# The first block in two groups of tokens, tile 0 first, with the rest between the expert rows

## The chip, the core and the metric

The kernel runs on one core of one Trainium2 chip. The metric is the time of one execution on the device in microseconds (us), of which the median of three runs is 2443.96 (2443.93 to 2444.59). The engines are named as in the profile: PE (TensorE matmul) and PEld (its weight load), DVE (VectorE), ACT (ScalarE), POOL (GpSimd), SP (SyncE, which here issues the loads of weights).

## What is computed

512 tokens of width 1024 pass through two blocks. The first is a mixer of two causal convolutions, then 512 x 8 x 16 experts that are looked up by key; the second is a feed-forward, an attention block and another feed-forward. Only the first block's front part is changed. Its reference, cut:

```python
hn = rms_norm(h, norm_mix_g)                      # h: 16 meta tokens, then 512 tokens
xv, bg, cg, ga, gg = split(hn @ w_in)             # each 512 wide
y_sc = bg * causal_depthwise_conv(cg * xv, sc_w)                  # 3 taps   ("sc", "bg")
u = causal_depthwise_conv(ga * sigmoid(gg), cf_w) + cf_b          # 31 taps  ("cf")
y_cf = silu(layer_norm(u, ln_g, ln_b))
h = h + concat(rms_norm(y_sc), rms_norm(y_cf)) @ w_out            # ("wout")
hn = rms_norm(h, norm_ffn_g)
q = hn @ w_q                                       # 8 heads ("wq"); scores against sub-keys
idx, gates = route(q)                              # 8 heads x 16 experts for each token
out = sum_k gates_k * gelu(u[idx_k] . hn) * v[idx_k]              # rows of peer_u, peer_v
h = rms_norm(h + out)
```

## The kernel before

**Tiles and stages.** The 512 tokens are four tiles of 128. The channels of the convolutions are four groups (`ct`) of 128. Weights come from HBM as chunks of 128 partitions x 2048 f32 (1 MB), in the order of the list `ORDER` (line 64), through a ring of three buffers `raw`; SP waits, in that order, until the chunk three places earlier is used. The first 14 chunks (cf, sc, bg, wout) are split: ACT copies each half chunk into a rounded form (`rounded`, line 1839) and DVE subtracts to get the rest (`split`, line 1103), 28 halves on each engine; a product is then three single-pass matmuls (`mm3`, line 598). Other products of this stage are plain f32, which PE runs as two passes.

**The first block, all tokens at once.** PE multiplies each chunk with the 528 tokens (`by_channel`, line 619), in two widths of 264; ACT takes the gate or the value out of the bank and DVE multiplies; the 31 taps of cf run on DVE, 30 of them as 512-wide operations for each of four `ct`, 120 in all (`conv`, line 1136). Then come the norms of the two halves, the product with `wout`, the residual, the norm (`row_out`, line 1669), its transposes, and the calls of the queries (`CALLS`, line 167): call c multiplies one head's query weights and the keys. The first two calls are for tile 0 alone, calls 2 to 7 for all tiles, and calls 8 and 9 load heads 0 and 1 a second time for tiles 1 to 3.

**The expert rows.** When tile 0's head 0 is routed (`route`, line 1708, on DVE), a loop over 512 rows begins; row i is expert slot i % 128 of tile i // 128. POOL gathers row i (line 2448: 1 MB, 128 tokens x 8 KB) into buffer i % 7 once row i - 7 is used. DVE multiplies it with the tile (`dot`, line 1744), ACT makes the weight (`weigh`) and, for rows in `ON_PE` (line 116), a diagonal matrix; PE then adds the row into banks 4 to 7 (`add_row`, line 754), two products of 512 columns in four passes; for the others DVE adds it (line 1750). Before row 128 every fourth row is DVE's, rows 128 to 263 are all PE's, and from row 264 on nearly all are DVE's. The remaining query calls run between rows 0 and 127, a sixteenth of a call at each row on PE. Routes run on DVE, one per 16 rows up to row 127, then two.

From row 264 on the second block's first half runs between the rows, at times that `clock(row)` (line 101) gives by the row's number, and after the last row the second half ends the kernel, on PE.

Of the kernel before, what the change touches and what calls it, by code (L numbers as in the profile page):

```python
# [7 lines left out]
P = 128  # L8
F = mybir.dt.float32
# [42 lines left out]
def chain_order(p):  # L52


    def ffn(f, d):
# [11 lines left out]
SPLIT_NAMES = ("cf", "sc", "bg", "wout")  # L67
# [3 lines left out]
def is_split(key):  # L71


    return key[0] in SPLIT_NAMES or key[0] in SPLIT_LATE and key[2] == "B"

# [15 lines left out]
EARLY = sum(c.key[0] in SPLIT_NAMES for c in SPLITS)  # L91
# [24 lines left out]
ON_PE = [i < HALF + 8 and not (i < 128 and i % 4 == 3) or LAST_ON_PE <= i < PAIRS - 2 for i in range(PAIRS)]  # L116
# [6 lines left out]
ROUTE_AT = [2 if _n < 8 else 0 for _n in range(32)]  # L123
# [43 lines left out]
CALLS = [(0, 0, 1), (1, 0, 1)] + [(h, 0, NT) for h in range(2, 8)] + [(0, 1, NT), (1, 1, NT)]  # L167
CALL_KEYS = [("wq", h) for h in range(8)] + [("wr", h) for h in range(2)]
CALL_OF = {(h, t): c for c, (h, a, b) in enumerate(CALLS) for t in range(a, b)}


def plan_banks():
    p = Plan()
    for stage, n in (("norm0", 10), ("cf", 16), ("sc", 16), ("bg", 4)):
        p.ring(stage, n)
    p.add("y_sc", [0, 1, 4, 5])
    p.add("ms_sc", [6])
    p.add("y_sc", [2, 3, 7, 0])
    p.add("mean", [1])
    p.add("var", [1])  # L180
    p.add("ms_cf", [6, 7])
    p.add("y_cf", [4, 5, 2, 3, 6, 7, 4, 5])
    p.add("hn", [0, 1])
    for c, (h, a, b) in enumerate(CALLS):
        p.add("q", [0, 1])
        p.add("S", [2, 3])
        if c == 0:
            p.add("hn", [0, 1, 2, 3, 0, 1])
# [42 lines left out]
def chunk_ends():  # L231
# [3 lines left out]
    for key, _ in ORDER:  # L235
        name, c, p = (*key, "")[:3]
        if name in ("cf", "sc"):
            ends[key] = (name, 4 * c + 3)
        elif name == "bg":
            ends[key] = (name, 2 * c + 1)  # L240
        elif name in ("wq", "wr"):
            ends[key] = ("q", 2 * CALL_KEYS.index(key) + 1)
        elif name in ("f1", "f2"):
# [9 lines left out]
        elif name == "gate":  # L253
            ends[key] = ("gate" + p, c)
        elif name == "br":
            ends[key] = ("br" + p, 4 * c + 3)
        elif name == "wo" and c % 2 == 1:
            ends[key] = ("wo" + p, 2 * (c // 2) + 1)
        elif name == "wout":
            ends[key] = ("y_cf", 6 + c // 2) if c % 2 else ("y_sc", 4 * (c // 2) + 3)  # L260
        else:
            mids += 1
            ends[key] = mids
# [29 lines left out]
def program(nc, x, meta, wts, uv, rows, cols, pos, ident, tri, mask, out):  # L293
    with ExitStack() as ctx:
# [56 lines left out]
        n_hi, n_lo = sem("norm_rounded"), sem("norm_split")  # L351
        padded, first_tap, taps_done = sem("padded"), sem("first_tap"), sem("conv_done")
        sq_wide, rt_wide, silu_cf = sem("wide_squared"), sem("wide_root"), sem("cf_silu")
        cen, nrm, y_rs = sem("cf_centred"), sem("y_scaled"), sem("y_rate")
        y_hi, y_lo = sem("y_rounded"), sem("y_split")
        sc_done = sem("sc_done")
# [26 lines left out]
        hbufs += [ar(f"early{i}", 17968 + 4096 * i, 4096, R).rearrange("p (s n) -> p s n", s=2) for i in range(2)]  # L383
        nss, nqs, nrs = small(25), small(25), small(25)
        hrs = small(4)
        h0 = ar("h0", 17952, 1024)
        XT = ar("xt", 0, 8448, R).rearrange("p (s k t) -> p s k t", s=2, k=8)
        YT = ar("yt", 17968, 8192, R).rearrange("p (s k t) -> p s k t", s=2, k=8)
        upad = ar("upad", 8448, 4 * 558).rearrange("p (c t) -> p c t", c=4)
        zpad = ar("zpad", 10680, 4 * 530).rearrange("p (c t) -> p c t", c=4)  # L390
        acc = ar("acc", 12800, 2048).rearrange("p (c t) -> p c t", c=4)
        ysc = ar("ysc", 14848, 2048).rearrange("p (c t) -> p c t", c=4)
        tmpw = [ar(f"tmpw{i}", a, 528) for i, a in enumerate((16896, 17424))]
        hs = [ar(f"hs{i}", a, 1024) for i, a in enumerate((18976, 20000))]
        etmp = [ar(f"etmp{i}", a, 512) for i, a in enumerate((21024, 21536))]
        sqb0 = ar("sq0", 22048, 1024)
        wide = [ar(f"wide{i}", 26160 + 512 * i, 512) for i in range(8)]
        rstd = ar("rstd", 16896, 512)
        yms, yrs, warm = small(8), small(8), small(1)
        assert 26160 + 4096 <= LOW  # L400
# [4 lines left out]
        HT = ar("ht", CHAIN + 4096, 4096).rearrange("p (k t) -> p k t", k=8)  # L405
        QT = [ar(f"qt{i}", CHAIN + 8192 + 1024 * i, 1024).rearrange("p (s t) -> p s t", s=2) for i in range(2)]
        kbuf = ar("keys", CHAIN + 2048, 2048)
        kv_ = kbuf.rearrange("p (g n) -> p g n", g=16)
        scr = ar("scr", CHAIN + 10240, 1024)
        diag = [ar(f"diag{i}", CHAIN + 11264 + 128 * i, 128) for i in range(8)]  # L410
        assert CHAIN + 12288 <= PAIR - 8192
# [77 lines left out]
        def half(s):  # L489

            return hbufs[s % 4 if s < 8 else s % 2]

        def half_was(s):

            return s - 4 if s < 10 else s - 2
# [37 lines left out]
        def after(key):  # L533

            s = W[key].s
            return s + 2 if s is not None and EARLY <= s < len(SPLITS) - 2 else None
# [11 lines left out]


        def loads(e):  # L550
# [13 lines left out]
            e.dma_start(colt[:], cols).then_inc(const_in, 16)  # L564
            for t in range(1, NT):
# [2023 lines left out]
```

## Time and profile before

| what | us |
|---|---|
| median of three runs | 2443.96 |
| profiled execution, span from first to last instruction | 2440.3 |
| until the first gather of an expert row | 243.1 |
| first to last gather issued | 243.1 to 1807.0 |
| busy in the span: PE, DVE, ACT, POOL | 2117.7, 1829.9, 1180.3, 751.1 |

The profile is one execution. A busy PE includes the drain of its pipeline, so PE's price of an operation is best read from a stage that it fills. A line can be a helper's: nearly all of ACT's work is recorded at line 1837, PE's at line 596, and DVE's two-operand operations at lines 1073 and 1079. Idle time of an engine matters only where it is the last to be ready.

### The profile page before, as it was taken

How to read it: one execution, taken by the hardware profiler on the slowest of the kernel's cores; microseconds unless marked ns; L12 is line 12 of the kernel's file. 1: busy time of each engine (PE TensorE's matmuls, PEld its weight loads, DVE VectorE, ACT ScalarE, POOL GpSimd, SP SyncE). 2: the span in 40 equal slices, each digit the busy share in tenths (PEclk: the TensorE clock that was granted, in tenths of full speed). 3: DMA queues.
4: the chain of work that ended last, by engine and by line, in shares of the span. 5: the costliest groups of instructions: out<-in, count | busy, mean ns of one | idle time of the engine just before them, and what ended most of it. 6: DMA issues, size and time to landing. Idle time of an engine off the chain costs nothing. (4 is left out here: it accounts for less than half of the span.)

```text
span 2440.3 us, 28668 instructions
## 1 busy us (share of the span) xinstructions
PE 2117.7 (87%) x9528; PEld 1505.2 (62%) x9528; DVE 1829.9 (75%) x3369; ACT 1180.3 (48%) x3781; POOL 751.1 (31%) x634
## 2 busy tenths in 40 slices
PE   6987898897777776999784688699989999999999
PEld 6966444343222223885343467388539988898997
DVE  6985686777988888989889988866675656656664
ACT  5213556555666665343455555433344446445443
POOL 0000445445554554233456544433320001100000
PEclk9988899999999998999896679799999999999999
DMA  5211999999999999999999999999986444224454
GB/s 200 86 52 52 377 417 414 422 404 421 419 421 421 416 420 369 390 405 420 417 402 368 377 406 420 416 403 420 421 343 207 177 175 161 75 99 156 177 187 138
DMA packets 107460, 760.89 MB, mean 312 GB/s; under 512 B 12064, under 2 KB 12832, under 8 KB 16432
## 3 DMA queue, kind: packets, MB, share of 16 engines
q0 software_dynamic: 73728, 536.90, 53.9%
q1 hardware_dynamic: 33584, 222.15, 23.9%
q8 instruction: 76, 1.25, 0.2%
q14 instruction: 72, 0.59, 0.1%
HBM read 756.91 MB, written 2.10 MB: 311 GB/s over the span
## 5 line engine op out<-in xcount | busy, mean ns | idle before, releaser
L2448 POOL DMA_INDIRECT pair<-in_uv,idx x512 | 639.6, 1249 | 850.3 <-DVE resid L1079 519.5
L1837 ACT ACTIVATE smalls<-smalls 128x1 f32<-128x1 f32 (+1 forms) x2058 | 540.1, 286 | 640.5 <-DVE smalls L1747 622.3
L1747 DVE CUSTOM_DVE_ANT_0 pair<-pair,hn 128x1024 f32<-128x1024 f32 x512 | 624.2, 1221 | 179.8 <-DMA pair<-in_uv,idx 178.4
L596 PE MATMUL bank<-pair,diag 128*128 128x512 f32 x928 | 452.3, 619 | 124.5 <-ACT diag L1837 124.3
L596 PEld LDWEIGHTS bank<-pair,diag 128*128 128x128 f32 x928 | 167.3, 192 | 389.9 <-ACT diag L1837 243.9
L596 PE MATMUL bank<-ft,raw 128*128 128x256 f32 x1664 | 375.4, 389 | 11.9 <-DVE ft L1073 11.9
L596 PEld LDWEIGHTS bank<-ft,raw 128*128 128x128 f32 x1664 | 324.6, 196 | 58.7 <-issue 12.7
L1079 DVE SCALAR_TENSOR_TENSOR resid<-pair,smalls,resid 128x1024 f32<-128x1024 f32 x275 | 352.4, 1281 | 0.6 <-ACT smalls L1837 0.6
L1073 DVE TENSOR_TENSOR half<-raw,half 128x1024 fp32r<-128x1024 f32 (+1 forms) x204 | 235.6, 1194 | 124.6 <-ACT half L1837 123.2
L1837 ACT ACTIVATE half<-raw 128x1024 fp32r<-128x1024 f32 (+1 forms) x204 | 199.5, 1026 | 128.9 <-PE bank L596 128.8
L596 PE MATMUL bank<-ft_hi,half 128*128 128x256 f32 x960 | 178.4, 287 | 1.5 <-DVE ft_early L1073 1.5
L596 PEld LDWEIGHTS bank<-ft_hi,half 128*128 128x128 f32 x960 | 151.3, 192 | 1.9 <-issue 1.8
L596 PE MATMUL bank<-raw,hidden 128*128 128x512 f32 x352 | 151.7, 592 | 0.1
L1837 ACT ACTIVATE smalls<-smalls,gat 128x1 f32<-128x1 f32 x512 | 143.3, 280 | 0.0
L596 PE MATMUL bank<-ft_late_hi,half 128*128 128x256 f32 x704 | 127.5, 284 | 2.3 <-DVE ft_late_lo L1073 2.3
L596 PE MATMUL bank<-ht,raw 128*128 128x512 f32 (+2 forms) x320 | 126.0, 538 | 0.7 <-ACT ht L1837 0.7
L2372 POOL TENSOR_TENSOR smalls<-smalls,mh 128x1 f32<-128x1 f32 (+1 forms) x21 | 15.8, 758 | 342.0 <-DVE smalls L1076 341.7
L596 PEld LDWEIGHTS bank<-raw,hidden 128*128 128x128 f32 x352 | 66.8, 190 | 83.8 <-issue 82.3
L596 PE MATMUL bank<-half,hidden_hi 128*128 128x512 f32 x352 | 110.8, 395 | 1.6 <-DVE half L1073 1.6
L596 PEld LDWEIGHTS bank<-ft_late_hi,half 128*128 128x128 f32 x704 | 109.5, 190 | 2.6 <-issue 2.5
L1837 ACT ACTIVATE diag<-idt,smalls 128x128 f32<-128x128 f32 x232 | 93.2, 402 | 21.4 <-ACT smalls L1837 0.4
L596 PE MATMUL bank<-ft_early,half 128*128 128x256 f32 x352 | 101.0, 287 | 0.0
(288 smaller groups left out, 2966.2 us busy)
## 6 DMA issues: line engine op xcount, KB each, us to landing
raw<-in_wts SPq DMA_DIRECT2D x196, 1024.0 KB
pair<-in_uv,idx POOLq DMA_INDIRECT x512
raw<-in_wts SPq DMA_DIRECT2D x10, 512.0 KB
raw<-in_wts SPq DMA_DIRECT2D x4, 720.0 KB
resid<-in_x SPq DMA_DIRECT2D x4, 512.0 KB, 6.3
out<-resid SPq DMA_DIRECT2D x8, 256.0 KB, 5.7
raw<-in_wts SPq DMA_DIRECT2D x2, 768.0 KB
rowt<-in_rows SPq DMA_DIRECT2D x1, 1076.0 KB, 12.6
```

The lines of the kernel that those rows point to most:

```text
L596: return e.matmul(o, a, b, start=start, stop=stop)
L1073: return e.tensor_tensor(o, a, b, op)
L1079: return e.scalar_tensor_tensor(out=o, in0=a, scalar=s, in1=b, op0=op0, op1=op1)
L1747: e.tensor_tensor_reduce(b[:, 0:1024], b[:, 0:1024], HN[i // 128], 1.0, 0.0, ALU.mult, ALU.add, actv[:, i % 8:i % 8 + 1]).then_inc(dotted, 1)
L1837: return e.activation(o, i, f, **kw)
L2372: e.tensor_tensor(nrs[0:n, c:c + 1], nqs[0:n, c:c + 1], mh[0:n, 0:1], ALU.pow).then_inc(n_rs, 1)
L2448: e.indirect_dma_start(pair[i % NPAIR], None, uv, bass.IndirectOffsetOnAxis(ap=idx[:, n % SLOTS, k:k + 1], axis=0)).then_inc(pairs_in[i % ...
```

## The change

1. **Two groups.** The first block runs for group 0 (the 16 meta tokens and tile 0: 144 columns, 128 of output) ahead of the row loop, and for group 1 (tiles 1 to 3: 384 columns) mostly between rows 0 and 104. The paced lists `other_steps` on PE, DVE, ACT and POOL hold the number of the row at which each step of group 1 is issued.
2. **No splitting here.** cf, sc, bg and wout are used as plain f32 (two passes a product); `rounded` and `split` are left to the second block.
3. **Loads.** For group 0 the chunks cf 0 to 3, sc 3, bg 0 and bg 1 go to the seven row buffers (`FIRST`), sc 0 to 2 through the ring, wout 0 to 3 to buffers of their own, and the keys are loaded early. Chunks cf 0 and cf 1 are used for group 1 ahead of the rows, from the same buffers. For group 1, cf 2 and cf 3, sc 0 to 3, bg 0 and 1 and wout 0 to 3 are loaded a second time through the ring (`REST_KEYS`), as are all eight query chunks: 16 calls, eight for tile 0 and eight for tiles 1 to 3. Gathers 0 to 6 wait until the early chunk in their buffer is used (`chunk_left`).
4. **Taps.** Group 0's 120 taps are 128 wide and go round among the channel groups; group 1's are 384 wide, of which DVE issues 1.55 a row from row 3 on.
5. **Which rows are on PE.** Up to row 175 rows 0 to 4, rows 91 to 98 and every sixth row are DVE's; of the first 264 rows 223 are on PE (before: 232).

The core of the diff:

```diff
-ORDER = ([(("cf", i), 2048) for i in range(4)] + [(("sc", i), 2048) for i in range(4)]
-         + [(("bg", i), 2048) for i in range(2)] + [(("wout", i), 2048) for i in (0, 2, 1, 3)]
-         + [(("wq", i), 2048) for i in range(8)] + [(("wr", i), 2048) for i in range(2)] + chain_order("A") + chain_order("B"))
+REST_KEYS = ([("wq", 0, 0), ("wq", 1, 0), ("cf", 2, 1), ("wq", 2, 0), ("cf", 3, 1), ("sc", 0, 1), ("sc", 1, 1), ("wq", 3, 0), ("sc", 2, 1), ("sc", 3, 1),
+              ("wq", 4, 0), ("bg", 0, 1), ("bg", 1, 1), ("wq", 5, 0), ("wout", 0, 1), ("wout", 2, 1), ("wq", 6, 0),
+              ("wq", 7, 0), ("wout", 1, 1), ("wout", 3, 1)] + [("wq", h, 1) for h in range(8)])
+ORDER = ([(("sc", i, 0), 2048) for i in range(3)] + [(k, 2048) for k in REST_KEYS] + chain_order("A") + chain_order("B"))
...
-ON_PE = [i < HALF + 8 and not (i < 128 and i % 4 == 3) or LAST_ON_PE <= i < PAIRS - 2 for i in range(PAIRS)]
+ON_PE = [(i >= 5 and not 91 <= i < 99 and i % 6 != 5 if i < 176 else i < HALF + 8) or LAST_ON_PE <= i < PAIRS - 2
+         for i in range(PAIRS)]
...
+CALLS = [(h, 0, 1) for h in range(8)] + [(h, 1, NT) for h in range(8)]
+CALL_AT = {c: (16 * (c - 2), 1) for c in range(2, 8)}
+CALL_AT.update({c: (110 + 8.5 * (c - 9), 1) for c in range(9, 16)})
+CALL_AT[8] = (104, 2)
...
+        def chunk_left(e, i):
+            stage, n = (("sc0", 3), ("bg0", 0), ("bg0", 1), ("cf1", 1), ("cf1", 3), ("cf0", 2), ("cf0", 3))[i]
+            e.wait_ge(full[B[stage, n].bank], B[stage, n].nth)
...
+            for c in range(4):
+                first_tile("cf", c)
+            for c in range(4):
+                first_tile("sc", c)
+                if c < 3:
+                    row_in(c + 2)
+            for c in range(2):
+                first_tile("bg", c)
+            other_cf = cf_other(0)
+            run(other_cf, 4)
...
+            def other_steps():
+                for j, (name, c) in enumerate([("cf", 2), ("cf", 3)] + [("sc", c) for c in range(4)] + [("bg", c) for c in range(2)]):
+                    yield 6.6 * j
+                    yield from other_tiles(name, c, ring((name, c, 1), 8), 6.6 * j)
+                yield 58
+                tile_squares(1, "ms_sc", 7)
+                for h in range(2):
+                    for i in range(3):
+                        yield 61 + 3 * (3 * h + i)
+                        e.wait_ge(gained, 6)
+                        y_part(1, "ysc", 3 * h + i, i, ring(("wout", 2 * h, 1), 4), 0)
+                yield 84
+                e.wait_ge(taps_done, 8)
+                colsum(1, "mean", YB[1][:, 4:8])
+                yield 87
+                e.wait_ge(sq_wide, 8)
+                colsum(1, "var", WIDE[1])
+                yield 92
+                tile_squares(1, "ms_cf", 9)
...
             for i in range(LAST_ON_PE):
-                if i % 16 == 0:
-                    steps = scores_in_steps(i // 16 + 2) if i < 128 else iter(())
                 if ON_PE[i]:
                     add_row(i)
-                next(steps, None)
+                others.until(i)
+                asked.until(i)
...
+                    others.until(i)
+                    if i in (12, 19):
+                        taps.append(late_taps[i // 19])
+                    if taps and i >= 3:
+                        due = min(120, int(1.55 * (i - 2)))
+                        pump(due - tapped_in)
+                        tapped_in = due
```

The first of the added loops is PE's for group 0, `other_steps` as shown is PE's for group 1, and the last lines are DVE's, behind the dot of row i, the addition of row i - 2 and four steps of a route. The other tiles' banks are 6 and 7 in turn, which ACT (gate, value) and DVE (the product) empty. On DVE group 1's steps are due at rows 9 to 49 (gates, sc taps, bg), 59 to 78 (adds of the sc part), 85 (centring), 88 to 90 (root and scaling) and 93 to 103 (adds of the cf part, norm); on ACT Silu is due at row 91, and the transposes of tiles 1 to 3 on PE at rows 99 to 103.

## Rows read from the trace of the kernel before

**Rows 1.** The page: 40 equal slices of the span, granted clock and DMA share in tenths.

```profile
PEclk9988899999999998999896679799999999999999
DMA  5211999999999999999999999999986444224454
```

**Rows 2.** Windows by stage: window, length, busy of each engine (count), PEclk, DMA share, GB/s.

```profile
0.00:243.00 243.00, 202.14 (x1228) 180.03 (x1228) 181.96 (x278) 82.29 (x122) 6.89 (x14) 0.93 0.27 98
243.00:590.00 347.00, 303.99 (x797) 145.97 (x798) 253.35 (x534) 201.05 (x782) 166.78 (x148) 0.94 1.00 407
590.00:915.00 325.00, 245.34 (x512) 87.68 (x511) 281.71 (x753) 203.30 (x816) 174.29 (x147) 1.00 1.01 419
915.00:1810.00 895.00, 755.74 (x2807) 533.05 (x2806) 735.04 (x1231) 403.23 (x1581) 378.38 (x308) 0.89 0.99 403
1810.00:2440.00 630.00, 610.48 (x4188) 558.44 (x4188) 377.83 (x577) 290.43 (x482) 24.77 (x19) 0.99 0.44 156
```

**Rows 3.** Windows of the gathers' line alone: POOL busy (gathers), PEclk, DMA share, GB/s.

```profile
243.00:915.00 672.00, 317.73 (x258) 0.97 1.00 413
```

**Rows 4.** Groups by form, 0 to 243 us: count | busy, mean ns | idle before.

```profile
L1079 DVE SCALAR_TENSOR_TENSOR acc<-upad,colt,acc 128x512 f32<-128x512 f32 x120 | 89.9, 751 | 3.7
...
L1073 DVE TENSOR_TENSOR half<-raw,half 128x1024 fp32r<-128x1024 f32 x20 | 23.6, 1220 | 2.0 <-ACT half L1837 2.0
...
L1837 ACT ACTIVATE half<-raw 128x1024 fp32r<-128x1024 f32 x20 | 20.0, 1046 | 38.0 <-PE bank L596 38.0
...
L596 PE MATMUL bank<-xt,half 128*128 128x264 f32 x384 | 52.3, 302 | 9.1 <-DVE xt L1073 9.1
...
L1837 ACT ACT_TABLE_LOAD x5 | 6.4, 1283 | 0.8 <-PEq L2579 0.7
...
L1237 DVE RECIPROCAL rstd<-rstd 128x512 f32<-128x512 f32 x1 | 3.4, 3353 | 0.7 <-ACT rstd L1837 0.7
...
L1837 ACT ACTIVATE acc<-acc,colt 128x512 f32<-128x512 f32 x4 | 3.2, 807 | 2.6 <-DVE acc L1073 2.6
...
L1073 DVE TENSOR_TENSOR zpad<-bank,tmpw 128x264 f32<-128x264 f32 x8 | 3.1, 425 | 0.0
...
L1073 DVE TENSOR_TENSOR acc<-acc,rstd 128x512 f32<-128x512 f32 x4 | 2.7, 687 | 0.0
```

**Rows 5.** Timeline, 218 to 250 us: start, duration, engine, line, operation.

```profile
218.88 1.28 DVE L1079 SCALAR_TENSOR_TENSOR hn<-resid,smalls,rowt 128x1024 f32<-128x1024 f32 x1 [0.67 <-POOL smalls L2372]
...
223.75 5.45 PE L596 MATMUL bank<-ht,raw 128*128 128x128 f32 x32
...
232.84 0.29 DVE L1683 MAX8 vals<-scores 128x8 f32<-128x128 f32 x1 [3.01 <-ACT scores L1837]
...
241.97 0.17 DVE L1079 SCALAR_TENSOR_TENSOR idx<-ef 128x16 uint32<-128x16 f32 x1
...
243.09 1.16 POOL L2448 DMA_INDIRECT pair<-in_uv,idx  x1 [14.58 <-DVE idx L1079]
...
249.77 1.22 DVE L1747 CUSTOM_DVE_ANT_0 pair<-pair,hn 128x1024 f32<-128x1024 f32 x1
```

**Rows 6.** Groups by form, 290 to 590 us, in the row loop.

```profile
L1747 DVE CUSTOM_DVE_ANT_0 pair<-pair,hn 128x1024 f32<-128x1024 f32 x112 | 136.4, 1223 | 75.6 <-DMA pair<-in_uv,idx 75.2
...
L1079 DVE SCALAR_TENSOR_TENSOR resid<-pair,smalls,resid 128x1024 f32<-128x1024 f32 x28 | 35.9, 1281 | 0.0
```

**Rows 7.** Timeline of two dots in a row on DVE.

```profile
275.97 1.22 DVE L1747 CUSTOM_DVE_ANT_0 pair<-pair,hn 128x1024 f32<-128x1024 f32 x1
...
277.11 1.23 DVE L1747 CUSTOM_DVE_ANT_0 pair<-pair,hn 128x1024 f32<-128x1024 f32 x1
```

**Rows 8.** Groups by form on PE, 1000 to 1100 us: passes of 256 columns.

```profile
L596 PE MATMUL bank<-ft,raw 128*128 128x256 f32 x465 | 100.5, 379 | 0.0
```

**Rows 9.** Windows of 4 us, PE alone: PE busy (passes), PEclk, DMA share, GB/s.

```profile
472.00:476.00 4.00, 2.27 (x3) 0.63 1.02 424
476.00:480.00 4.00, 4.00 (x6) 0.51 1.02 424
```

More of the change, by code:

```diff
@@ new lines, in cf_other, with run, tile_squares @@
+            def cf_other(c):
+                if c == 0:
+                    for n in range(4, 10):
+                        taken(e, "norm0", n)
+                return other_tiles("cf", c, chunk_of("cf", c))
+            def run(steps, n=99):
+                for _ in range(n):
+                    if next(steps, None) is None:
+                        break
+            def tile_squares(g, stage, nth):
+                o, done = fresh(stage + str(g), 0)
+                e.wait_ge(sq_wide, nth)
+                for i in range(OUT[g] // P):
+                    for ct in range(4):
+                        ins = mm(o[:, i:i + 1], WIDE[g][:, ct, i * P:(i + 1) * P], onest[:, 0:1], ct == 0, ct == 3)
+                ins.then_inc(done, 1)
@@ L754, in add_row, with calls @@
+            def calls():
+                for c in range(2, len(CALLS)):
+                    yield from scores_in_steps(c)
             def add_row(i):
@@ new lines, in y_mean @@
+            def y_mean(stage, a, b_):
+                o, out_ = filled(e, stage, 0)
+                ts(yms[:, a:b_], o[:, 0:b_ - a], 1.0, EPS, ALU.mult, ALU.add).then_inc(out_, 1)
+            for ct in range(4):
+                u_made(0, ct)
+                taps.append(conv(0, "cf", ct, ct + 1))
+                if ct == 1:
+                    for i in range(2, 5):
+                        mean_of(0, i)
+                pump((9, 8, 11, 60)[ct])
+            for ct in range(4):
+                z_made(0, ct)
@@ new lines, in rooted, with silu_made @@
+            def rooted(g):
+                act(warm, warm, ACT.Sqrt).then_inc(s_step, ss.up())
+                taken(e, f"var{g}", 0)
+                act(RSTD[g], RSTD[g], ACT.Sqrt).then_inc(rt_wide, 1)
+                e.wait_ge(s_step, ss.n)
+                act(warm, warm, ACT.Silu).then_inc(s_step, ss.up())
+            def silu_made(g):
+                e.wait_ge(nrm, g + 1)
+                for ct in range(4):
+                    act(YB[g][:, 4 + ct, :], YB[g][:, 4 + ct, :], ACT.Silu, scale=col("ln_g", ct),
+                        bias=col("ln_b", ct)).then_inc(silu_cf, 1)
@@ L2437, in pool @@
             e.wait_ge(padded, 4)
-            for h in range(2):
-                filled(e, "y_cf", 6 + h)
-            first = Paced(chain("A"))
+            first, others = Paced(chain("A")), Paced(other_steps())
             for i in range(PAIRS):
```

865 lines of the change are left out of this document (481 added, 384 removed).

## Prediction

> **What bounds the kernel now.** I read the page's slices first [rows 1], then the five stages as windows [rows 2], then the gathers alone [rows 3]. Until 243 us no row of experts is gathered: DMA is 0.27 busy, PE 202 of 243 us, DVE 182, and the gathers of the row loop have not begun. From 243 to 915 us the DMA share is 1.00 to 1.01 and PE and DVE are below it (PE 304 of 347 us, DVE 253 of 347, then 245 and 282 of 325) [rows 2]: this stage is bound by DMA, and the dot of a row waits 75.2 of its 75.6 us of idle time for its gather [rows 6]. 915 to 1810 us holds the other rows beside the second block's first half (0.99), and 1810 to 2440 is PE alone, 610 of 630 us [rows 2]. The change edits work ahead of row 264 only; what follows is paced by the row's number, so a shift of row 264 moves the end by as much. The gathers before 915 us are 258, in 672 us [rows 3]; I call 243 us the start S and 672 us the length R of these rows. The time is then 2444 + (S' - 243) + (R' - 672), made against the profiled 2440.3 us; the median of the runs shown, 2443.96, is 3.7 us above that span, and I keep that distance.
>
> **Removed ahead of the rows.** Three quarters of the first block's tokens, and the splitting of 14 weight chunks: 28 halves at 1.22 us on DVE and 1.05 on ACT, of which [rows 4] shows the larger form, x20. A product was three single passes (a pass of 264 columns in the form x384 [rows 4]); now it is two passes of plain f32. Such a pass of 256 columns is 100.5 us / 465 = 0.215 us [rows 8], so I take 0.43 for 512 columns, 0.32 for 384, 0.12 for 144 and 0.11 for 128. With the splitting gone nothing of ACT or DVE stands between a chunk's landing and its product.
>
> **S', the start of the rows.** Tile 0's rows are normed as before, but its second row goes out one square earlier; I put its first product at 11.4 us. Then PE has ten chunks of 32 passes: 10 x 3.9 = 39 us, and three groups of eight transposes in between, 3.3 us: 54 us. DVE has 120 taps of 128 columns. DVE's price by width, from 264 columns at 0.425 us and 512 at 0.687 [rows 4], is 0.15 us + 0.00106 per column, so a tap of 128 is about 0.30 us where one of 512 was 0.75 [rows 4]: 36 us, and some 5 us for the rest. They begin when the first chunk is multiplied and its sigmoid made, at 20 us, and end at 62. The tail to tile 0's normed row is serial: sums for mean and variance with a 3.4 us product queued between them (5.2), epsilon, root and its table of 1.28 (2.0), reciprocal and scaling (1.7; the reciprocal is 3.35 us at 512 columns), Silu at 0.35 for each of four (0.81 at 512 columns), square and gain (2.6 together), mean square (0.9), two products of 3.4 (6.8), add, square, rate and row (4.0): 23 us, so 85; the durations they are scaled from are in [rows 4]. Before, from that row (218.88 + 1.28) to the first gather took 22.9 us [rows 5], with a product for tile 2 inside; without it I take 19. That is 104; for hand-overs between engines I add 3. **S' = 107 us**, bounds 98 and 120.
>
> **R', what is added between the rows.** 24 chunks are loaded after the start (before: 6), the eight of the queries twice. 18 more at 2.5 us (a gather or chunk of 1.05 MB at 419 GB/s [rows 2]) are 45 us of the DMA that bounds this stage: R' is at least 717. Nothing hides that.
> This far DMA alone. Rows 0 to 84 also carry the other three tiles, so I add each engine:
> - DVE: 85 dots at 1.14 us (start to start [rows 7]) 97; 19 rows added on DVE at 1.28 [rows 6] 24; 5.6 routes at 9.3 (232.84 to 242.14 [rows 5]) 52; 120 taps of 384 columns at 0.6 (between 0.55 by the price above and 0.61 from the 512-wide tap) 72; gates, values, adds 14. Sum 259.
> - PE: 66 rows of four passes, 1.72 each, 114; eight chunks of 32 passes of 384, 82; six products of 512 columns and four steps, 21; 5.3 query calls at about 6 (5.45 for 32 passes [rows 5], and keys) 32; a mean 3. Sum 252.
> - DMA: 85 rows and 14 chunks at 2.5: 248.
> Three engines within 5%. Each waits in order for the others: DVE at a gate's drain for PE, PE at a fresh bank for DVE, ACT's weights of the next row behind a fill. The seven row buffers let one run ahead by seven rows, which was enough for DMA at 1.00 beside PE at 0.88 [rows 2], but now no engine has slack to make a wait up. I take 270, bounds 259 and 310.
> Rows 85 to 104 hold a serial chain (mean, centre, square, variance, root, scale, Silu, product, norm). DVE: 19 dots 22, 10 adds 13, routes 11, wide steps 14: 60 us. Five hand-overs let it wait. Each costs a row of ACT and PE, 3 to 5 us, since the awaited step stands behind that row's own work on its engine; PE's, ACT's and POOL's next rows are queued behind. I take 20: 80 us, bounds 65 and 110.
> Rows 105 to 264: 154 rows and 10 chunks at 2.5: 410, less the seven rows landed while DVE waited, 17. To row 176 PE has 60 rows (103) and eight calls of three tiles (88): 191 us, against 200 of DMA. Where PE had gaps its clock fell to 0.51 to 0.63 [rows 9]; for such a fall after row 98, with little slack, I add 10. With the first landing (6.7 us from issue to dot [rows 5]): 7 + 270 + 80 + 410 - 17 + 10 = **760 us**, 88 more than now.
>
> **Smaller edits.** SP's ring of three slots is passed in the order of use; I followed it by rows, and only the chunk of the fourth query call comes close: freed at row 14 and wanted at row 16, 6 us for 2.5 to 5 us of transfer, so nothing, or at most 3 us. Four w_out loads, seven early chunks and keys move to SP's head: 19 MB by 52 us at the 419 GB/s of [rows 2], needed from 56 on for w_out and 88 for keys, hidden. Nine fewer rows on PE cost DVE nine times 1.28 and are counted. Gathers 0 to 6 wait for early chunks in their buffers; the last of these is read just after the first query call, some 10 us ahead. ACT: 201 us for half of the 258 rows [rows 2, 3], 1.6 us a row, and some 50 us in all beside 350: no bound.
>
> **Sum.** S' - 243 = -136; R' - 672 = +88; together -48: **2396 us**.
> On transfers the Trainium skill speaks against the change: "DMA: Bandwidth & Descriptors", Specifications, puts the memory's limit for a core near 358 GB/s. By that a chunk would be an estimated 2.9 us, the 18 chunks 53 us, and the forecast 2404. The trace differs: 419 GB/s over 325 us [rows 2].
>
> **Rivals.**
> *DMA alone sets it.* The seven buffers swallow every wait, and R' is 717: -136 + 45, 2353 us. For it: the old stage held DMA at 1.00 with PE 304 of 347 us busy [rows 2]. Against it: DVE's sum is above DMA's in rows 0 to 84. Chance 0.15.
> *In-order waits eat the start (slower).* If the first 104 rows take over 398 us (3.8 us a row, where I have 350, 3.4), the gain is gone. Its place is the shared two banks of the other tiles: PE may not fill until DVE and ACT have drained, these stand behind their own rows, and at three full engines a wait of 0.8 us in each row does it. At 4.2 us a row it gives 2396 + 87 = 2483. For it: the three sums within 5%; DVE was 0.73 busy and PE 0.88 in the old stage [rows 2]. Chance 0.16.
> *The start comes later.* If tile 0's products run at the lower clock (as in [rows 9]) and 39 us become 78, S' is about 142 and the time 2431. Against it: PE is fed without a gap from 11 us on. Chance 0.10.
> *They cancel.* Later start and slower rows by halves: within 5 us of 2444, about what a measurement of this kernel can tell from no change. Chance 0.07.
>
> **How the numbers follow.** The forecast has 0.52. Faster by over 0.2% are it, the first and the third rival: 0.77; within 0.2%: 0.07; slower: 0.16. For the range I take S' and R' to their bounds: 98 and 717 give 2344, and 120 with 270 to 310 and 80 to 110 gives 2479; leaving a tenth at each side, 2350 to 2455.
>
> **What would show it.** First gather near 107 us: right for S'; if late, look at the last tap (62 us) and at tile 0's normed row (85). Gathers per 50 us: now 19 (258 in 672 us [rows 3]); I expect 15 to 16 until row 85, 12 around rows 85 to 104, then 18 to 20. DMA share about 0.92 in rows 0 to 84 and a dip below 0.8 near rows 85 to 104: right; 1.00 throughout would be the first rival. DVE and PE over 0.9 busy in rows 0 to 84. PE idle for DVE, or DVE for PE's banks, by more than 60 us before row 104 would be the second. From row 264 on every stage should last as now; a difference there would make the prediction wrong in a way that no sum here holds.

## The result and the profile after

The changed kernel takes **2423.53 us** (median of four runs, 2421.65 to 2425.88) where the kernel before takes 2444.28 on the same chip (2443.93 to 2446.69): a ratio of 0.9913, interval 0.9899 to 0.9927. It is 20.8 us faster. The forecast was 2396, 48 us faster. The sign was right, and so was the place where the change could lose; the size was not.

The page's slices of after, to be read against [rows 1]: granted clock, DMA share, and what DMA moved, each slice 60.6 us long.

```profile
PEclk9989988899999999999895698799989999999999
DMA  9399978799999999999999999999985544224554
GB/s 374 129 366 358 391 301 311 294 349 408 415 403 421 422 421 375 394 408 421 409 399 367 382 410 421 416 399 419 421 329 204 179 178 146 88 88 157 183 183 139
```

Gathers now run from the second slice on. But from the third slice to the ninth, 121 to 545 us, the bytes stand at 294 to 391 GB/s, where the first 347 us of rows of the kernel before had 407 [rows 2]. To see which rows pay, I cut the trace where the forecast cut it, at the first gather (105.1 us) and at the dots of rows 85, 105 and 258 on VectorE (416.9, 498.3 and 912.9 us; in the kernel before they are at 483.5, 539.0 and 929.9 us). Columns: window, length, busy time of PE, PEld, DVE, ACT and POOL with counts, granted clock of TensorE (1.00 is its upper level), DMA share, GB/s.

```profile
105.10:416.90 311.80, 259.78 (x782) 138.27 (x780) 241.38 (x507) 144.06 (x552) 117.65 (x103) 0.91 0.89 347
416.90:498.30 81.40, 59.85 (x166) 30.28 (x165) 62.88 (x114) 42.33 (x137) 29.17 (x26) 0.85 0.82 307
498.30:912.90 414.60, 358.25 (x927) 160.94 (x926) 337.94 (x867) 252.93 (x1003) 212.04 (x176) 1.00 1.00 409
```

The step of the forecast and what it became:

| step | forecast, us | measured, us |
|---|---|---|
| S', first gather | 107 | 105.1 |
| first gather to the dot of row 85 | 7 + 270 | 311.8 |
| rows 85 to 104 | 80 | 81.4 |
| rows 105 to 258, with 10 for the clock | 420 | 414.6 |
| less: gather 258 ahead of its dot | 17 | 12.9 |
| R', gather 0 to gather 258 | 760 | 794.9 |

The same two gathers are 673.7 us apart in the kernel before, so R' grew by 121.2 us instead of 88, and the start came 138.0 us earlier; together -16.8, and the spans differ by -17.4 (2422.9 against 2440.3). What follows lasts as before: gather 258 comes 16.8 us earlier and the end 17.4. The result lies 27.5 us above the forecast: R' adds 34.9; the start takes off 1.9, the 672 us that I had read as R 1.7, the median's distance from the span 3.1 (0.6 us now, 3.7 before), and the rest 0.6. **The miss lies between the first gather and row 85, +34.8 us.** There no engine is full: in 311.8 us PE is busy 259.8 and DVE 241.4, and the DMA share is 0.89. Windows of 25 us show where (the same columns).

```profile
100.00:125.00 25.00, 14.27 (x81) 10.71 (x79) 14.67 (x37) 8.59 (x31) 11.46 (x11) 0.87 0.84 335
125.00:150.00 25.00, 12.52 (x32) 6.52 (x33) 23.31 (x45) 10.86 (x38) 8.04 (x7) 0.65 0.77 285
150.00:175.00 25.00, 24.37 (x69) 12.46 (x69) 18.89 (x36) 16.33 (x61) 11.86 (x10) 1.00 1.01 422
...
325.00:350.00 25.00, 18.50 (x43) 8.22 (x42) 11.82 (x26) 7.34 (x29) 5.65 (x5) 0.89 0.72 262
350.00:375.00 25.00, 21.71 (x60) 11.07 (x58) 19.61 (x47) 7.49 (x30) 6.54 (x6) 0.86 0.78 294
375.00:400.00 25.00, 19.82 (x40) 8.25 (x40) 13.10 (x23) 9.88 (x41) 8.03 (x8) 0.86 0.66 236
...
425.00:450.00 25.00, 13.79 (x36) 6.97 (x36) 16.63 (x23) 16.40 (x47) 5.77 (x6) 0.80 0.74 283
450.00:475.00 25.00, 23.92 (x66) 12.38 (x67) 16.02 (x25) 12.91 (x45) 7.87 (x9) 0.86 0.76 275
```

From 150 to 300 us TensorE has hardly a gap. There is a hole at the first rows (100 to 150) and one from 325 to 400, gathers 67 to 83, in which PE, DVE and DMA all fall together. Nothing is overloaded there; they wait for each other. Who waits for whom from 320 to 400 us (total, times, longest):

```profile
ACT smalls L1982 <- DVE smalls L1837: 44.9, 14, 8.1
POOL pair L2654 <- PE bank L645: 33.7, 14, 4.7
DVE resid L1170 <- PE bank L645: 30.0, 6, 6.8
...
PE bank L645 <- ACT diag L1982: 17.8, 6, 3.6
...
POOL pair L2654 <- DVE resid L1170: 18.0, 2, 9.7
```

VectorE waits 30.0 us in six waits of up to 6.8 us for a bank of TensorE, to add into `resid`. These are the six additions of w_out's first half for tiles 1 to 3. The timeline of one (start, duration, engine, line, operation; in brackets the idle time before it and what ended it):

```profile
337.32 1.22 DVE L1837 CUSTOM_DVE_ANT_0 pair<-pair,hn 128x1024 f32<-128x1024 f32 x1
...
341.66 3.60 PE L645 MATMUL bank<-raw,y 128*128 128x512 f32 x8
...
345.36 0.75 DVE L1170 SCALAR_TENSOR_TENSOR resid<-bank,smalls,resid 128x512 f32<-128x512 f32 x1 [6.82 <-PE bank L645]
...
346.56 1.22 DVE L1837 CUSTOM_DVE_ANT_0 pair<-pair,hn 128x1024 f32<-128x1024 f32 x1
...
347.81 0.29 ACT L1982 ACTIVATE smalls<-smalls 128x1 f32<-128x1 f32 x2 [8.06 <-DVE smalls L1837]
...
349.54 2.58 PE L645 MATMUL bank<-pair,diag 128*128 128x512 f32 x4 [3.40 <-ACT diag L1982]
```

VectorE has done the dot of row 65, and then the addition is next in its order. Its product stands one row ahead of it in TensorE's order, but behind the passes of the rows that TensorE still has to add, and these have just begun. VectorE stands still for 6.82 us; so no dot is made, ACT gets no weight for 8.06 us, and TensorE, once the product and a step of a query call behind it are done, has no row to add and stands still for 3.40. Each pays for the other, and the gathers wait for their buffers behind both. These additions are due at every third row from 62 to 77.

### The profile page after: what moved, and what is told of

It reads as the page before. It is cut to its first block and busy times, and to the rows that moved or that the text cites. A ratio compares the mean times of both kernels' runs of the same rounds, so it can differ in the third digit from the quotient of the medians.

```text
span 2422.9 us, 28611 instructions
## 1 busy us (share of the span) xinstructions
PE 2123.6 (88%) x9412; PEld 1490.5 (62%) x9412; DVE 1800.9 (74%) x3459; ACT 1164.1 (48%) x3802; POOL 754.3 (31%) x635
## 5 line engine op out<-in xcount | busy, mean ns | idle before, releaser
L1982 ACT ACTIVATE smalls<-smalls 128x1 f32<-128x1 f32 x2060 | 540.4, 286 | 674.8 <-DVE smalls L1837 656.9
L645 PE MATMUL bank<-pair,diag 128*128 128x512 f32 x892 | 443.8, 626 | 125.3 <-ACT diag L1982 122.8
L1170 DVE SCALAR_TENSOR_TENSOR resid<-pair,smalls,resid 128x1024 f32<-128x1024 f32 x284 | 363.4, 1280 | 1.1 <-ACT smalls L1982 1.0
L1164 DVE TENSOR_TENSOR half<-raw,half 128x1024 fp32r<-128x1024 f32 (+2 forms) x184 | 212.0, 1191 | 122.6 <-ACT half L1982 121.2
L1982 ACT ACTIVATE half<-raw 128x1024 fp32r<-128x1024 f32 (+2 forms) x184 | 179.5, 1023 | 90.9 <-PE bank L645 90.7
L645 PE MATMUL bank<-ht,raw 128*128 128x128 f32 (+1 forms) x512 | 128.0, 384 | 4.2 <-DMA raw<-in_wts 3.4
L645 PEld LDWEIGHTS bank<-ht,raw 128*128 128x128 f32 x512 | 85.4, 194 | 61.4 <-issue 26.4
L1170 DVE SCALAR_TENSOR_TENSOR y<-u,colt,y 128x128 f32<-128x128 f32 (+1 forms) x240 | 103.1, 477 | 1.9 <-ACT y L1982 1.4
```

Of the source, the lines that this page charges most:

```text
L645: return e.matmul(o, a, b, start=start, stop=stop)
L1164: return e.tensor_tensor(o, a, b, op)
L1170: return e.scalar_tensor_tensor(out=o, in0=a, scalar=s, in1=b, op0=op0, op1=op1)
L1982: return e.activation(o, i, f, **kw)
```

## The experiments

The first four kernels each change one thing in the changed kernel; the others start from the first one. They ran on three chips, on which the kernel before took 2443.64 us (the first four kernels), 2441.52 (the next four) and 2442.96 (the last four), and the four times of the first kernel, adds_late, lie near 2400 twice and near 2408 twice. So a difference of under some 4 us from its median says little by itself, and there I go by the dots in the trace.

**The additions three rows later.** The product stays at row 61, so the addition now stands four rows behind it instead of one.

```diff
-                        yield 62 + 3 * (3 * h + i)
+                        yield 65 + 3 * (3 * h + i)
```

> The changed kernel (2423.5 us), with one number changed: VectorE's six additions of the other tiles' products with w_out (first branch) stand three rows later in its order, at rows 65, 68 ... 80 instead of 62, 65 ... 77. The products themselves, on TensorE, stay at rows 61, 64 ... 76. Theory W (waits in order: an addition that stands one row behind its product holds VectorE until TensorE has caught up, and TensorE then stands still for the dots that VectorE did not do): in the changed kernel these six additions waited 6.26, 6.82, 2.05, 2.92, 5.09 and 6.81 us for TensorE, 30 us, and the DMA share was 0.72, 0.78 and 0.66 around them; with three rows between, the waits fall below 6 us together, the DMA share of 325 to 400 us rises above 0.85, and the time falls by 12 to 30 us, to 2394 to 2412. Theory L (load: VectorE and TensorE are simply full, 230 and 248 of 300 us in rows 0 to 84, and any order costs the same): same instructions, so no change, 2419 to 2428.

Measured 2403.77 us (2399.56 to 2408.14), ratio to before 0.9831 (0.9809 to 0.9854): 20 us less than the changed kernel, with the same instructions (17 by the spans of the two profiled executions, 2405.7 against 2422.9). The group of these additions by form (count | busy, mean ns | idle before), from 105 to 417 us in the changed kernel and from 105 to 393 us in this one, and this one's windows by the same rows:

```profile
L1170 DVE SCALAR_TENSOR_TENSOR resid<-bank,smalls,resid 128x512 f32<-128x512 f32 x6 | 4.5, 750 | 30.0 <-PE bank L645 30.0
```

```profile
L1170 DVE SCALAR_TENSOR_TENSOR resid<-bank,smalls,resid 128x512 f32<-128x512 f32 x6 | 4.5, 743 | 0.1
```

```profile
105.20:392.80 287.60, 247.76 (x783) 133.88 (x782) 241.55 (x507) 144.42 (x552) 116.50 (x103) 0.93 0.95 375
392.80:478.30 85.50, 64.76 (x164) 33.69 (x165) 62.91 (x113) 42.13 (x136) 28.07 (x25) 0.79 0.78 295
```

The six waits are gone, 0.1 us instead of 30.0, and the dot of row 85 comes at 392.8 us instead of 416.9. Theory W holds for this place: one row of distance cost 24 us there. Four of them are lost again in rows 85 to 104, which take 85.5 us instead of 81.4.

**VectorE's load cut.**

```diff
-                    ins = stt(dst, src[:, ct, LEAD[g] + j:LEAD[g] + j + OUT[g]], ..., dst, ALU.mult, ALU.add)
+                    m = OUT[g] if g == 0 or kind == "sc" else 16
+                    ins = stt(dst[:, 0:m], src[:, ct, LEAD[g] + j:LEAD[g] + j + m], ..., dst[:, 0:m], ALU.mult, ALU.add)
```

> The changed kernel (2423.5 us), but the 120 taps of the long convolution of tiles 1 to 3, on VectorE beside rows 2 to 80, work on 16 of 384 columns, so most of that convolution is left out. By the widths a tap then takes some 0.17 us instead of 0.61: 53 us of VectorE's work gone, the order of everything unchanged. Theory L (load of VectorE): rows 0 to 84 take 25 to 45 us less, 2380 to 2400. Theory W (waits in order between VectorE and TensorE): the six additions at rows 62 to 77 still stand one row behind their products, VectorE comes to them earlier and waits longer; 0 to 12 us less, 2411 to 2424. In the trace W wants the six waits at 30 us or more, L wants VectorE's idle time unchanged.

Measured 2413.79 us (2411.82 to 2417.45), 10 us less for 46 us less work (the 120 taps 24.2 us instead of 69.9; a narrow one took 0.23 us, not 0.17). Its waits from 320 to 400 us:

```profile
DVE resid L1170 <- PE bank L645: 33.2, 6, 8.0
```

VectorE came to its additions earlier and waited longer, 33.2 us instead of 30.0. That is W's reading; the 10 us say that load has a small part.

**TensorE's load cut.** Passes 1 to 6 of eight are left out of each product for tiles 1 to 3.

```diff
                     for kt in range(8):
-                        ins = mm(o[:, 0:SPAN[1]], w[:, kt, j * P:(j + 1) * P], XT1[kt], kt == 0, kt == 7)
+                        if kt in (0, 7):
+                            ins = mm(o[:, 0:SPAN[1]], w[:, kt, j * P:(j + 1) * P], XT1[kt], kt == 0, kt == 7)
```

> The changed kernel (2423.5 us), but each product of the first block for tiles 1 to 3 uses two of its eight passes of 384 columns (most of that product is left out): of the 8 chunks that TensorE multiplies beside rows 0 to 60, 96 of 128 passes go, about 31 us at 0.32 us a pass, and some more ahead of the rows. VectorE, ACT and DMA as before. Theory L (load, TensorE the fullest with 248 of 300 us): the rows take 20 to 35 us less, and the time is 2388 to 2404, less what the start gains (not over 5 us). Theory W (the loss sits at the additions of rows 62 to 77 and in the chain of rows 85 to 104, where TensorE's products of 384 columns are done): rows 0 to 60 were at a DMA share of 0.94 already, so at most 12 us less, 2410 to 2424.

Measured 2420.55 us (2418.47 to 2421.18), 3 us less, as W expected. The six additions waited 28.7 us here. The 3 us hide two parts that work against each other. From the first gather to the dot of row 85 the kernel took 301.4 us, 10 less than the changed kernel. But the first gather came at 109.0 us, 3.9 later: the shorter products ahead of the rows left gaps on TensorE (1.00 of 4 us busy from 72 to 76 us), and its granted clock then stood at 0.57 from 76 to 80 us and at 0.50 from 92 to 96, where it was 1.00 in the changed kernel.

**Transfers cut.**

```diff
-                e.dma_start(wbufs[c.slot][:, 0:c.n], wts[at_, :, 0:c.n])...
+                n = 256 if c.key[0] in ("cf", "sc", "bg", "wout") and c.key[2] == 1 else c.n
+                e.dma_start(wbufs[c.slot][:, 0:n], wts[at_, :, 0:n])...
```

> The changed kernel (2423.5 us), but the 12 chunks that are loaded a second time for tiles 1 to 3 (cf, sc, bg, w_out) move only 256 of their 2048 columns, so their products use old weights: 12 x 7/8 of 2.5 us = 26 us of DMA time gone, all in rows 0 to 84; nothing else is changed. Theory T (transfers: DMA stays the bound of these rows, as it was before the change): 20 to 28 us less, 2396 to 2404. Theories W and L (DMA was idle for 33 of 300 us in these rows since TensorE and VectorE did not give the row buffers back): 0 to 8 us less, 2415 to 2424, and the DMA share of rows 0 to 84 falls from 0.89 to about 0.81.

Measured 2421.84 us (2419.62 to 2425.38): 1.7 us for 26 us of transfers. From the first gather to that of row 85 the DMA share fell from 0.89 to 0.83, and the stretch took as long (303.4 us against 303.1). Theory T falls for these rows.

**Rows 0 to 4 on TensorE.** In the kernel with the late additions, the condition `i >= 5` goes:

```diff
-ON_PE = [(i >= 5 and not 91 <= i < 99 and i % 6 != 5 if i < 176 else i < HALF + 8) or ...
+ON_PE = [(not 91 <= i < 99 and i % 6 != 5 if i < 176 else i < HALF + 8) or ...
```

> The kernel of adds_late (2403.8 us), and rows 0 to 4, which VectorE adds by itself in the changed kernel, go to TensorE like the others (row 5 of each six stays with VectorE): five additions of 1.28 us less on VectorE beside its first routes and taps, five rows of four passes more on TensorE, which stood still for 22.7 us there (115 to 137 us) for the weights of row 5. Theory W (waits in order are what is left above the engines' sums, and the first rows are one of the places: DMA share 0.83 and 0.77 from 100 to 150 us): the first twelve rows take 4 to 10 us less, and the time is 2394 to 2400. Theory E (the first rows wait for their landings anyway, and the row buffers make up for the rest before row 64): the gain is gone by row 64, 2401 to 2407.

Measured 2400.22 us (2393.30 to 2403.85); the interval of its ratio, 0.9786 to 0.9855, holds that of the kernel without the edit, so the time alone doesn't settle it. In the trace TensorE's wait at the start falls from 23.0 to 10.1 us and the dot of row 85 comes at 386.1 instead of 392.8 us, and the span is 6.4 us shorter (2399.3 against 2405.7). The first rows are a place of waiting, worth 3 to 7 us.

**Rows 91 to 98 on TensorE.** In the kernel with the late additions, the exception for these rows goes:

```diff
-ON_PE = [(i >= 5 and not 91 <= i < 99 and i % 6 != 5 if i < 176 else ...
+ON_PE = [(i >= 5 and i % 6 != 5 if i < 176 else ...
```

> The kernel of adds_late (2403.8 us), and seven of the rows 91 to 98, which VectorE adds by itself, go to TensorE (row 95 stays): 9 us less on VectorE, 28 passes (12 us) more on TensorE in the stretch of the chain of rows 85 to 104, where TensorE's longest wait is 8.1 us for the weights of the next row that it adds. Theory W: the steps of the chain that VectorE awaits from TensorE (variance 5.5 us, mean square 5.8, the second branch's additions) stand behind those rows on TensorE and come later, so the stretch gets no faster: 2402 to 2412. Theory L (VectorE's load bounds this stretch, 60 us counted of 80): 2393 to 2398.

Measured 2417.88 us (2417.81 to 2423.29): 14 us slower than adds_late (10 by the spans) for less work on VectorE, 6 us beyond what W expected. Its waits from 385 to 490 us:

```profile
DVE resid L1170 <- PE bank L645: 16.8, 6, 5.6
DVE smalls L1167 <- PE bank L645: 14.2, 1, 14.2
```

The mean square of the second branch, for which VectorE waited 5.8 us, now stands behind rows 91 and 92 on TensorE and holds VectorE for 14.2 us, and the additions behind it, which stand one row behind their products too, wait 16.8 us in six where they waited 4.4 in four. TensorE had been busy only 64.8 of the 85.5 us of rows 85 to 104, and yet 12 us more work on it made them 10.4 us longer: in this chain, rows added on the engine that the chain waits for cost nearly their whole time.

**The chain spread out.** Taps at 1.65 a row; mean, centring and variance three to four rows earlier; what awaits them one to two rows later. The main lines of it:

```diff
-                        due = min(120, int(1.55 * (i - 2)))
+                        due = min(120, int(1.65 * (i - 2)))
...
-                yield 84
+                yield 80
                 e.wait_ge(taps_done, 8)
...
-                yield 85
+                yield 82
                 centred(1)
-                yield 88
+                yield 87
                 eps_added(1)
-                yield 89
+                yield 90
...
-                        yield 92 + 2 * t + h
+                        yield 93 + 2 * t + h
```

> The kernel of adds_late (2403.8 us), with the chain of rows 85 to 104 spread out in the orders of the engines and no work changed: taps at 1.65 a row instead of 1.55 (the last at row 75), mean four rows earlier on TensorE, centring three, squares three and the variance three rows earlier; behind it VectorE takes variance, root, scale and mean square 1 to 2 rows later after the step that it awaits, and the second branch's six additions one row later. Theory W: waits of VectorE for TensorE and ACT in this stretch (5.5, 3.2, 5.8, 3.3 us in adds_late) fall to half or less, the dip of the DMA share (0.77 and 0.61 from 400 to 450 us) fills to above 0.85, and the time is 2388 to 2397. Theory L (load): unchanged, 2400 to 2407.

Measured 2394.54 us (2393.98 to 2395.50), 9 us less. Rows 85 to 104 took 73.6 us from dot to dot instead of 85.5; from the first dot to that of row 85 the kernel took 283.3 us instead of 280.8. The dip did not fill as far as expected: the share is 1.01 from 400 to 425 us, but 0.69 in the 25 us behind.

**The queries' second chunks cut.** As with the chunks above, for `wq` of tiles 1 to 3:

```diff
+                n = 256 if c.key[0] == "wq" and c.key[2] == 1 else c.n
```

> The kernel of adds_late (2403.8 us), but the eight chunks of the queries that are loaded a second time for tiles 1 to 3 (rows 105 to 176) move 256 of their 2048 columns, so these queries use old weights and other rows of experts are picked: 8 x 7/8 of 2.5 us = 17.5 us of DMA time gone. Theory T for this stretch (DMA bounds rows 105 to 176, share 0.99 to 1.0 there; each chunk costs its transfer, as the forecast has it): 14 to 20 us less, 2384 to 2390. Theory L (TensorE bounds it, 24.5 of 25 us busy from 500 to 625 us, and the transfer is hidden): 0 to 6 us less, 2398 to 2404.

Measured 2406.63 us (2404.00 to 2408.14): nothing gained for 17.5 us of transfers, and rows 105 to 176 took as long (208.5 us against 208.0).

**TensorE and DMA cut together.** The first kernel has both cuts of the first block; the second has the small `wq` chunks and

```diff
-                        ins = mm(o[:, 0:n], wv[:, kt, s * P:(s + 1) * P], src[:, kt, :], kt == 0, kt == 7)
+                        if a == 0 or kt in (0, 7):
+                            ins = mm(o[:, 0:n], wv[:, kt, s * P:(s + 1) * P], src[:, kt, :], kt == 0, kt == 7)
```

> The kernel of adds_late (2403.8 us) with the cuts of products_short and chunks_small together: products of the first block for tiles 1 to 3 use two of eight passes, and the 12 chunks loaded a second time for them move 256 of 2048 columns (most of that block is left out for these tiles). Theory C (in rows 12 to 64 TensorE, 25 of 25 us busy, and DMA, share 0.97, are full together, so that cutting one of them alone gave nothing: the forecast's 2.5 us for a chunk is a real cost, hidden only while TensorE is as full): the cut of both gives 14 to 28 us, 2376 to 2390, and it stands at row 64 already. Theory O (some order in that stretch, not the engines' work, sets its pace): 0 to 8 us, 2396 to 2404.

> The kernel of adds_late (2403.8 us) with the cut of query_small (eight chunks of the queries for tiles 1 to 3 move 256 of 2048 columns), and these eight query calls use two of their eight passes of 384 columns on TensorE, 96 of 128 passes or about 31 us left out, in rows 105 to 176. Theory C (there TensorE, 24.6 of 25 us busy, is the first limit and DMA, 79 transfers of 2.5 us or 198 of 207 us, the next one right behind): both cut, the 71 rows go at the pace of their own transfers, 178 to 185 us instead of 207, and the time is 2374 to 2384. Theory O (waits of single steps there, such as the 8 to 9 us of VectorE for the scores of the first call): 2395 to 2404.

Measured 2383.63 us (2382.13 to 2392.45) and 2386.26 us (2382.87 to 2388.30): 20 and 17.5 us less than with the late additions alone, the second 2 us short of what C expected, its 71 rows in 189.2 us instead of 208.0. The single cuts of the first block were made without the late additions, so I compare the rows ahead of those additions: from the dot of row 12 to that of row 57 the changed kernel took 154.2 us, adds_late 153.9. The windows of these rows for the changed kernel, for the one with the chunks cut, for the one with TensorE's cut, and for the one with both:

```profile
153.00:307.20 154.20, 149.81 (x477) 82.88 (x475) 131.55 (x279) 79.49 (x302) 60.10 (x53) 0.99 0.95 379
```

```profile
152.80:307.80 155.00, 149.87 (x478) 83.04 (x476) 131.38 (x280) 79.45 (x303) 60.29 (x53) 0.99 0.90 335
```

```profile
156.90:302.00 145.10, 113.85 (x317) 57.33 (x315) 132.26 (x279) 80.06 (x303) 56.84 (x53) 0.90 0.99 405
```

```profile
154.60:292.40 137.80, 112.40 (x317) 56.48 (x315) 131.12 (x280) 79.69 (x303) 55.86 (x53) 0.91 0.96 383
```

Windows of 500 to 650 us with the late additions, with the small query chunks, and with both cuts:

```profile
500.00:650.00 150.00, 145.99 (x439) 76.94 (x438) 119.67 (x296) 89.21 (x350) 66.97 (x60) 1.00 1.00 405
```

```profile
500.00:650.00 150.00, 145.97 (x439) 76.93 (x438) 119.93 (x296) 88.31 (x351) 69.03 (x60) 1.00 0.98 376
```

```profile
500.00:650.00 150.00, 120.15 (x313) 53.83 (x314) 130.50 (x318) 97.49 (x379) 77.60 (x64) 0.95 1.01 411
```

In the first group the cut of DMA alone gains nothing. The cut of TensorE alone gains 9 us of these rows and leaves them to DMA (share 0.99, 405 GB/s), and both cuts together gain 16 and leave them to VectorE, 131.1 of 137.8 us busy. In the second TensorE is as full with the small chunks (145.97) as without, and DMA only moves less (376 GB/s); when TensorE is cut too, the rows run at 411. Theory C holds for the first group: TensorE is the limit and DMA lies right behind it, so a cut of DMA alone shows nothing and a cut of TensorE alone shows only a part. For rows 105 to 176 no run cuts TensorE alone by as much, so how much of the 18.8 us takes both cuts is not shown; the last kernel below comes nearest.

**All orders together.** Late additions, spread chain, rows 0 to 4 on TensorE; the second kernel also gives every third row from 108 to 175 to VectorE:

```diff
-ON_PE = [(i >= 5 and not 91 <= i < 99 and i % 6 != 5 if i < 176 else ...
+ON_PE = [(not 91 <= i < 99 and (i % 6 != 5 if i < 108 else i % 3 != 2) if i < 176 else ...
```

> The whole computation: the kernel of chain_spread (2394.5 us) with rows 0 to 4 on TensorE as in start_on_pe. Theory W (three separate places of waiting, each gives its part): start_on_pe had its 85th dot 6.7 us earlier than adds_late, so 2386 to 2392. Theory E (the gains of one place are lost at the next): 2392 to 2398.

> The whole computation: the kernel of both_orders, and from row 108 to 175 VectorE adds every third row by itself instead of every sixth: about 11 rows less on TensorE, 11 x 1.72 = 19 us, and 11 x 1.28 = 14 us more on VectorE, which is 19 to 22 of 25 us busy there. Theory C (TensorE is the limit of rows 105 to 176 and DMA is next, 198 of 207 us): 5 to 10 us less than both_orders, 2378 to 2386. Theory O (something else sets the pace of that stretch): no change against both_orders, or up to 5 us more.

Measured 2387.08 us (2385.93 to 2393.12) and **2383.11 us** (2378.91 to 2384.83), the second at a ratio of 0.9758 (0.9742 to 0.9774) to before. It does the whole computation and beats both kernels, by 60 and by 40 us. The step from the first to the second, 4.0 us in the medians, is a little below the 5 to 10 expected. With some 19 us of rows off TensorE, rows 105 to 176 took 202.6 us instead of 206.6, and from 500 to 650 us DMA moved 411 GB/s instead of 403, as much as with both cuts. The windows of the second by the same rows:

```profile
104.20:383.30 279.10, 257.86 (x814) 138.78 (x815) 237.10 (x503) 147.66 (x558) 119.79 (x103) 0.97 0.97 386
383.30:456.70 73.40, 57.89 (x156) 30.46 (x155) 61.19 (x112) 40.76 (x135) 31.45 (x26) 0.82 0.87 339
456.70:866.90 410.20, 345.93 (x883) 154.18 (x882) 350.04 (x878) 249.69 (x992) 219.16 (x176) 0.99 1.01 414
```

## Why the prediction was right in sign and wrong in size

**The start: right.** S' is 105.1 us against 107. The first product is at 11.40 us (11.4), the last tap ends at 62.7 (62), tile 0's normed row at 87.1 (85), and the stretch behind it took 18 us (19). The price of a tap by its width (0.30 us at 128 columns) held, if anything a little high: ten of them in a row took 2.71 us. The 120 taps of 384 columns took 69.9 us (72 forecast).

**The engines' sums for rows 0 to 84: right within 8%.** Up to the dot of row 85 VectorE was busy 241.4 us (259 forecast), TensorE 259.8 (252). DMA moved 347 GB/s for 311.8 us, which is 258 us at the 419 GB/s of [rows 2] (248).

**The allowance for waits: the step that failed.** "I take 270, bounds 259 and 310" left 11 us above the fullest engine. From the first dot (112.0) to that of row 85 the stretch took 304.9 us, 34.9 more. It was inside the bounds, at their upper end. The late additions take 24.1 of these 35 us back (280.8) and the first rows on TensorE another 6.3 (274.5). With all orders mended the stretch takes 275.6 us (both_orders) and 273.3 (more_on_dve), so some 30 of the 35 us were the order of the steps; the last 3 to 6 are not traced to a cause. Nor is 270 a stretch without waits: in both_orders VectorE still waits 16.2 us for TensorE's banks there. The rows of the products (61, 64 ...) and of their additions (62, 65 ...) stand in the code, but the prediction gave no step of rows 58 to 84 a wait of its own, as it did for the five hand-overs of rows 85 to 104.

**Rows 85 to 104: right** (81.4 against 80), for the reason given: VectorE was busy 62.9 of them (60 forecast). That the rest is waiting is shown from both sides, by the spread chain (-11.9 us in these rows) and by the rows put on TensorE (+10.4). The 10 us for a lower clock behind row 98 did not come as such: the granted clock was 0.85 in rows 85 to 104 and 1.00 from there to row 258.

**"Nothing hides that": wrong as a mechanism.** The 45 us of DMA for 18 chunks were to be the floor. The transfers of twelve chunks cut by 26 us gave 1.7, and eight by 17.5 us gave none: in rows 12 to 57 and 105 to 176 TensorE is as full, and hides them. The forecast had it at 191 us beside 200 of DMA in rows 105 to 176. It was in fact busy 198.3 of their 206.6 us (first line; the second is a later stretch, with TensorE free):

```profile
498.30:704.90 206.60, 198.33 (x598) 104.47 (x597) 157.33 (x378) 122.95 (x481) 95.99 (x83) 1.00 0.99 397
690.00:915.00 225.00, 173.72 (x370) 62.78 (x368) 192.97 (x519) 139.67 (x562) 124.20 (x102) 1.00 1.01 419
```

That the time of rows 105 to 258 came out near (414.6 against 420) is in part luck: the wrong limit lies close to the right one, and 10 of the 420 us stood for a clock that did not fall.

**The rivals.** DMA alone (2353) did not come: its 717 us for R' were 795 here, and 749.6 even in the best kernel. The slower rival, in-order waits, was the mechanism at work, and its point was right: it said that the gain would be gone if the first 104 rows took over 398 us, and they took 386.3 from dot to dot, with 17 us of gain left. Its place was wrong. It was to be the banks that the other tiles' products share. VectorE's waits at those steps (u, z and y) make 20.7 us between 105 and 320 us, TensorE shows none for these banks, and the 30.0 us came behind, at the additions. The sign that was set for it, over 60 us of VectorE waiting for TensorE's banks before row 104, was just met: 61.7 us from 105 to 497 us. The late start did not come: the granted clock was 1.00 over the first 100 us.

**What would show it.** I asked for 15 to 16 gathers per 50 us until row 85; they were 14.0 (85 in 303.1 us). I asked for DVE and PE over 0.9 busy; they were 0.77 and 0.83, and that alone points to waits, not load. The dip of the DMA share below 0.8 came in rows 85 to 104 (0.74 and 0.76), but at rows 67 to 83 already, and at the first rows too (0.77).

## What to carry to other kernels

Where two engines take each other's results in a fixed order, look at the distance in that order between a product and the step that takes it, and compare it with how far the one engine trails the other: here one row cost 24 us and four rows cost nothing. Three engines within 5% of each other are a warning in two ways: a wait on one can't be made up by another, and cutting one alone gains little or nothing (9 us for TensorE, none for DMA, 16 for both in rows 12 to 57), so a load is tested by cutting two at once. In a stretch in which every engine's busy share falls, as here from 325 to 400 us, look for a wait; do not look for the bound.

## What the runs showed of the hardware

A DMA share near 1 did not mean that DMA was the limit. From 500 to 650 us the share was 0.98 at 376 GB/s with the small query chunks and 1.00 at 405 without, and taking the bytes away changed no time. The rate alone did not tell the limit either: with TensorE's products cut, rows 12 to 57 stood at 0.99 and the same 405 GB/s, and there a cut of the bytes as well took another 7 us off (145.1 to 137.8). What told the two apart were the cuts. The highest rate of a long stretch was 419 GB/s (690 to 915 us, share 1.01). The Trainium skill, "Perfetto Trace Analysis", Identifying the Most-Contended Engine, says to judge DMA by HBM utilization, a rate of bytes, and calls occupancy misleading with 16 engines; on occupancy the traces here agree, with these numbers, but the rate did not settle it by itself. The limit near 358 GB/s that the Trainium skill, "DMA: Bandwidth & Descriptors", Specifications, states (there half of what two cores share) did not show in this kernel, which runs on one core: 419 over 225 us.

TensorE's clock at the first rows of the changed kernel (window, length, busy times, granted clock, share, GB/s):

```profile
112.00:116.00 4.00, 2.80 (x14) 1.81 (x13) 2.45 (x4) 2.01 (x9) 3.51 (x3) 1.00 1.01 426
116.00:120.00 4.00, 0.00 (x0) 0.00 (x0) 3.00 (x6) 2.62 (x10) 0.84 (x2) 0.84 1.01 426
120.00:124.00 4.00, 0.00 (x0) 0.00 (x0) 3.87 (x11) 1.15 (x5) 1.29 (x2) 0.50 1.02 424
...
136.00:140.00 4.00, 2.52 (x3) 1.18 (x4) 3.90 (x8) 1.36 (x6) 1.43 (x1) 0.50 0.54 164
140.00:144.00 4.00, 4.00 (x12) 2.17 (x11) 4.00 (x7) 1.55 (x6) 1.02 (x1) 0.68 0.57 233
144.00:148.00 4.00, 4.00 (x15) 2.27 (x14) 2.71 (x6) 3.34 (x9) 2.88 (x3) 1.00 0.77 254
```

TensorE did its last pass at 114.8 us and stood still until 137.5. The granted clock was 0.50, the lower level of 1.2 GHz, from 120 us until after it had begun again, and its first row took 3.78 us for four passes where the second one, from 143.6 us, took 1.88. So on TensorE the wait cost some 1.9 us more than its own 22.7. The kernel paid less for it: with rows 0 to 4 on TensorE 12.9 us of the wait were gone, and the dot of row 85 came 6.7 us earlier.
